# Routing of a two-layer expert kernel: logits with stationary weights on two column ranges, top two by eight-largest passes

## The diff under test

The route matmuls now hold the weights stationary, 64 columns from each chunk's start, and stream the 256 tokens: even chunks into partitions 0 to 63 of a bank and odd chunks into 64 to 127. VectorE copies the sum out and two matmuls with a folding matrix (two identities added) give the logits with tokens on partitions. GpSimd multiplies the norm's scale into the route weights once, so the copies of the transposed x are plain ones, of two chunks each. ScalarE runs a Sqrt on a constant before B, and an Exp after each of the two square roots. The top two are found by `V.max`, which gives the eight largest of a row: once on the logits, once on a key (rank weight in 1/64ths, plus one for the largest). The group's exponent and the difference of the two values are formed after the mask. The first one-hot matrix is made in two halves, by token tile, and the first gather reads them in that order. Copies of the gathered chunks come before the gates. Two of the sums of x into the accumulators move behind expert 0's second half. The diff leaves out declarations (CR is 64, `fold_r` 36 columns of `small`, four semaphores) and the changed count of the semaphore in phase C.

```diff
...
@@ -93,7 +94,7 @@
     common[:, C_TRI:C_ONES] = p[:, None] < p[None, :]
     common[:, C_ONES:C_SLOTID] = 1.0
     common[:, C_SLOTID:C_RANKW] = np.arange(T + CAP)
-    common[:, C_RANKW:C_THR] = EXPERTS - np.arange(EXPERTS)
+    common[:, C_RANKW:C_THR] = (EXPERTS - np.arange(EXPERTS)) / (2 * EXPERTS)
     common[:, C_THR:C_COMMON] = CAP * np.arange(1, MAX_ROUNDS + 1) + 0.5
 
     l0 = np.zeros((P, C0_SIZE), np.float32)
...
@@ -562,7 +568,8 @@
             every = A["bias"].rearrange("p (n k) -> p n k", k=GRID_W)
             pool.tensor_tensor(every, every, namask.unsqueeze(1).broadcast_to([P, BIAS_ROWS * HEADS, GRID_W]),
                                ALU.add).then_inc(s_biasm, 1)
-            route = w_route[:, :].rearrange("p (l c n) -> p l c n", l=2, c=DC)
+            route = w_route[:, 0:2 * DC * ROUTE].rearrange("p (l c n) -> p l c n", l=2, c=DC)
+            pool.memset(w_route[:, 2 * DC * ROUTE:], 0.0).then_inc(s_rw, 1)
             for l in range(2):
                 pool.dma_start(route[:, l, :, 0:GROUPS],
                                a["moe_w_rg"][l].rearrange("(p c) n -> p c n", p=P)).then_inc(s_load["route"], 16)
...
@@ -576,6 +583,12 @@
                            a["od_w_in"][0, :, 3072:3104].rearrange("(p c) n -> p c n", p=P)).then_inc(s_load["gates"], 16)
             pool.dma_start(b_gates[:, :], bcast(a["od_gate_bias"][0], 32)).then_inc(s_load["gates"], 16)
 
+            pool.wait_ge(s_load["route"], 128)
+            pool.wait_ge(s_load["gmoe"], 32)
+            each = w_route[:, 0:2 * DC * ROUTE].rearrange("p (k n) -> p k n", n=ROUTE)
+            pool.tensor_tensor(each, each, g_dealt[:, 0:2 * DC].unsqueeze(2).broadcast_to([P, 2 * DC, ROUTE]),
+                               ALU.mult).then_inc(s_rw, 1)
+
             for h in range(HEADS):
                 pool.wait_ge(s_rl, h + 1)
                 for t in range(TT):
...
@@ -609,12 +622,12 @@
                     act.wait_ge(s_load["gmoe"], 32)
                     for p in (2, 3):
                         act.wait_ge(s_xTp, 4 * n + p + 1)
-                        for k in range(2):
-                            c = 2 * p + k
-                            nc.scalar.activation(xnT_of(n)[:, c, :], bank(p)[:, k * T:(k + 1) * T], ACT.Copy,
-                                                 scale=g_norm(n)[:, c:c + 1]).then_inc(s_xTa, 1)
+                        nc.scalar.copy(xnT_of(n)[:, 2 * p:2 * p + 2, :],
+                                       bank(p).rearrange("p (c t) -> p c t", c=2)).then_inc(s_xTa, 1)
                 act.wait_ge(s_ms, n + 1)
                 nc.scalar.activation(small[:, 12:14], small[:, 10:12], ACT.Sqrt).then_inc(s_rt, 1)
+                if n % 2:
+                    nc.scalar.activation(small[:, 81:82], ones[:, 0:1], ACT.Exp)
                 act.wait_ge(s_rs, n + 1)
 
             def inv_rms(t):
...
@@ -733,6 +746,8 @@
             copy_probsT(5)
             copy_probsT(6)
             copy_probsT(7)
+            act.wait_ge(s_load["cst"], 16)
+            nc.scalar.activation(small[:, 80:81], ones[:, 0:1], ACT.Sqrt)
 
             moe("B", 0)
 
...
@@ -846,12 +861,16 @@
 
                 def copy_bank(p):
                     dve.wait_ge(s_xTp, 4 * n + p + 1)
+                    if n % 2:
+                        V.tensor_copy(xnT_of(n)[:, 2 * p:2 * p + 2, :],
+                                      bank(p).rearrange("p (c t) -> p c t", c=2)).then_inc(s_xTv, 1)
+                        return
                     for k in range(2):
                         c = 2 * p + k
                         V.tensor_scalar(xnT_of(n)[:, c, :], xT_bank(n, p)[:, k * T:(k + 1) * T], g_norm(n)[:, c:c + 1],
                                         None, ALU.mult).then_inc(s_xTv, 1)
 
-                if n:
+                if n == 2:
                     dve.wait_ge(s_load["gmoe"], 32)
                 copy_bank(0)
                 copy_bank(1)
...
@@ -884,7 +903,10 @@
                 s = ms[l]
                 st = M["st"]
                 norm(2 * l + 1)
+                dve.wait_ge(s_lp, l + 1)
+                V.tensor_copy(M["Ss"], bank(6)[:, 0:T]).then_inc(s_lpc, 1)
                 dve.wait_ge(s_load["route"], 128)
+                dve.wait_ge(s_load["gmoe"], 32)
                 dve.wait_ge(s_load["cst"], 16)
                 dve.wait_ge(s["logits"], l + 1)
                 for t in range(TT):
...
@@ -896,7 +918,6 @@
                 link(V.reduce_max(gm, lg, AX))
                 gmb = gm.unsqueeze(2).broadcast_to([P, TT, GROUPS])
                 ge = st[:, 0:8].rearrange("p (t g) -> p t g", t=TT)
-                V.tensor_tensor(ge, lg, gmb, ALU.subtract).then_inc(s["gsub"], 1)
 
                 w = [M["work"][:, j * 64:(j + 1) * 64] for j in range(8)]
                 w4 = [v.rearrange("p (t g e) -> p t g e", t=TT, g=GROUPS) for v in w]
...
@@ -909,46 +930,41 @@
                 join(2)
                 link(V.reduce_max(st[:, 10:12], g1, AX))
 
-                for t in range(TT):
-                    V.tensor_scalar(g2[:, t], g1[:, t], st[:, 10 + t:11 + t], NEG, ALU.is_lt, ALU.mult).then_inc(dvc, 1)
-                join(2)
+                link(V.tensor_tensor(g2, g1, st[:, 10:12].unsqueeze(2).broadcast_to([P, TT, GROUPS]), ALU.is_lt))
                 for t in range(TT):
                     le = L3[:, t, GROUPS:ROUTE].rearrange("p (g e) -> p g e", g=GROUPS)
-                    V.tensor_tensor(w4[2][:, t], le, g2[:, t].unsqueeze(2).broadcast_to([P, GROUPS, PER_GROUP]),
-                                    ALU.add).then_inc(dvc, 1)
+                    V.scalar_tensor_tensor(w4[2][:, t], g2[:, t].unsqueeze(2).broadcast_to([P, GROUPS, PER_GROUP]), NEG, le,
+                                           ALU.mult, ALU.add).then_inc(dvc, 1)
                 join(2)
                 oh = [M["oh"][:, j * 64:(j + 1) * 64].rearrange("p (t e) -> p t e", t=TT) for j in range(2)]
                 m3 = M["mask"].rearrange("p (t e) -> p t e", t=TT)
 
-                def top(src, vmax):
-
-                    link(V.reduce_max(vmax, src, AX))
-                    for t in range(TT):
-                        V.scalar_tensor_tensor(w3[4][:, t], src[:, t], vmax[:, t:t + 1], rankw,
-                                               ALU.is_equal, ALU.mult).then_inc(dvc, 1)
-                    join(2)
-                    link(V.reduce_max(st[:, 12:14], w3[4], AX))
-
-                def one_hot(j):
-                    for t in range(TT):
-                        V.tensor_scalar(oh[j][:, t], w3[4][:, t], st[:, 12 + t:13 + t], None,
-                                        ALU.is_equal).then_inc(dvc, 1)
-
-                top(w3[2], st[:, 16:18])
-                one_hot(0)
+                best = [M["work"][:, 8 * j:8 * j + 8] for j in range(4)]
+
+                for t in range(TT):
+                    V.max(best[t], w3[2][:, t]).then_inc(dvc, 1)
                 join(2)
-                link(V.scalar_tensor_tensor(w3[5], oh[0], NEG, w3[2], ALU.mult, ALU.add))
-                top(w3[5], st[:, 18:20])
-                for t in range(TT):
-
-                    V.scalar_tensor_tensor(m3[:, t], w3[4][:, t], st[:, 12 + t:13 + t], oh[0][:, t],
-                                           ALU.is_equal, ALU.add).then_inc(s["mask"], 1)
-                one_hot(1)
-                V.tensor_tensor(st[:, 20:22], st[:, 18:20], st[:, 16:18], ALU.subtract).then_inc(s["esub"], 1)
+                for t in range(TT):
+                    V.scalar_tensor_tensor(w3[4][:, t], w3[2][:, t], best[t][:, 1:2], rankw,
+                                           ALU.is_ge, ALU.mult).then_inc(dvc, 1)
                 join(2)
-
+                for t in range(TT):
+                    V.scalar_tensor_tensor(w3[5][:, t], w3[2][:, t], best[t][:, 0:1], w3[4][:, t],
+                                           ALU.is_equal, ALU.add).then_inc(dvc, 1)
+                join(2)
+                for t in range(TT):
+                    V.max(best[2 + t], w3[5][:, t]).then_inc(dvc, 1)
+                join(2)
+                key = M["work"][:, 16:32].rearrange("p (t k) -> p t k", t=TT)
+                V.tensor_tensor(m3, w3[5], key[:, :, 1:2].broadcast_to([P, TT, EXPERTS]), ALU.is_ge).then_inc(s["mask"], 2)
+                for j in range(2):
+                    V.tensor_tensor(oh[j], w3[5], key[:, :, j:j + 1].broadcast_to([P, TT, EXPERTS]), ALU.is_equal).then_inc(dvc, 1)
+                join(2)
                 dve.wait_ge(s["mask"], 2)
                 link(V.tensor_scalar(w3[6], m3, 1e4, -1e4, ALU.mult, ALU.add))
+                V.tensor_tensor(ge, lg, gmb, ALU.subtract).then_inc(s["gsub"], 1)
+                value = M["work"][:, 0:16].rearrange("p (t k) -> p t k", t=TT)
+                V.tensor_tensor(st[:, 20:22].unsqueeze(2), value[:, :, 1:2], value[:, :, 0:1], ALU.subtract).then_inc(s["esub"], 1)
                 dve.wait_ge(s["rank"], l + 1)
                 link(V.tensor_tensor(rk3, bank(4)[:, 288:352].rearrange("p (t e) -> p t e", t=TT), w3[6], ALU.add))
 
```

(69 more changed lines are left out.)

## The program it belongs to

```python
def hier_route(x2, w_rg, b_rg, w_re, b_re):
    T = x2.shape[0]
    pg = jax.nn.softmax((x2 @ w_rg).astype(jnp.float32) + b_rg.astype(jnp.float32), axis=-1)
    p_top, g_sel = lax.top_k(pg, 1)
    le = ((x2 @ w_re).astype(jnp.float32) + b_re.astype(jnp.float32)).reshape(T, MOE_GROUPS, MOE_EXPERTS_PER_GROUP)
    le_sel = le[jnp.arange(T), g_sel[:, 0]]
    pe = jax.nn.softmax(le_sel, axis=-1)
    v2, i2 = lax.top_k(pe, MOE_TOP_K)
    gate = p_top * v2 / jnp.sum(v2, axis=-1, keepdims=True)
    eid = g_sel * MOE_EXPERTS_PER_GROUP + i2
    return eid.astype(jnp.int32), gate

def reference(...):
    for layer in range(DEPTH):
        ...
        x = x + hier_moe(rms_norm(x, moe_norm[layer]), moe_w_rg[layer], moe_b_rg[layer], moe_w_re[layer],
                         moe_b_re[layer], moe_w_gate[layer], moe_w_up[layer], moe_w_down[layer])
    return x
```

## Where the time went without the edit

| what | value |
|---|---|
| median of 3 runs | 1161.43 us |
| the profiled execution | 1162.22 us |
| its span in the profile | 1160.4 us |
| TensorE busy | 879.7 us (76%) |
| TensorE weight loads busy | 510.6 us (44%) |
| VectorE busy | 237.3 us (20%) |
| ScalarE busy | 169.1 us (15%) |
| GpSimd busy | 41.5 us (4%) |
| chain that ended last | TensorE 48%, DMA 45%, VectorE 2%, ScalarE 1%, issue 1% |
| HBM read | 436.91 MB, 377 GB/s over the span |
| mean granted TensorE clock | 0.88 |

### Its profile

The page is one execution under the profiler, slowest core; times in us unless marked ns, Lnnn a source line. Parts: engine busy times, 40 slices in busy tenths (PEclk is TensorE's granted clock), DMA queues, the critical chain, the costliest instruction groups (busy, mean ns, idle before and its releaser), DMA issues.

```text
span 1160.4 us, 20228 instructions
## 1 busy us (share of the span) xinstructions
PE 879.7 (76%) x9135; PEld 510.6 (44%) x9135; DVE 237.3 (20%) x784; ACT 169.1 (15%) x459; POOL 41.5 (4%) x46
## 2 busy tenths in 40 slices
PE   9999995666576757566899999987575676666666
PEld 4454663434344434343544556644242443433343
DVE  2351421111012111110234435211110111111111
ACT  1141310101011101000224232211010110101011
POOL 1651000000000000000000000000000000000000
PEclk9999998879888887888999998988787787878789
DMA  9992999999999999999973258999999999999996
GB/s 347 336 324 99 380 428 425 429 425 429 426 428 426 426 429 424 429 426 425 393 292 118 100 227 353 383 424 429 426 428 426 426 428 425 430 425 427 426 426 271
DMA packets 46261, 439.26 MB, mean 379 GB/s; under 512 B 4640, under 2 KB 5888, under 8 KB 21344
## 3 DMA queue, kind: packets, MB, share of 16 engines
q1 hardware_dynamic: 43632, 433.96, 89.7%
q0 software_dynamic: 1088, 2.97, 1.1%
q10 hardware_dynamic: 1456, 1.04, 0.3%
HBM read 436.91 MB, written 1.05 MB: 377 GB/s over the span
## 4 chain that ended last, share of the span: by engine, by line
PE 48%; DMA 45%; another core or an unknown queue 2%; DVE 2%; ACT 1%; issue 1%; SPq 0%; POOL 0%; DVEq 0%
DMA mem<-in_moe_w_up 44%; PE psum L1311 43%; PE psum L1449 3%; PE psum L1441 1%; PE psum L1332 1%; DMA mem<-in_ev_w_in 1%; SPq L440 0%; DVE mem L962 0%; PE psum L1318 0%; ACT mem L645 0%; DVE mem L1112 0%; DVE mem L1108 0%; PE psum L1610 0%; PE psum L1376 0%
## 5 line engine op out<-in xcount | busy, mean ns | idle before, releaser
L1311 PE MATMUL psum<-mem 128*32 128x256 f32 (+3 forms) x7114 | 671.7, 438 | 258.8 <-DMA mem<-in_moe_w_up 226.2
L1311 PEld LDWEIGHTS psum<-mem 128*32 128x32 f32 (+2 forms) x7114 | 346.8, 132 | 554.9 <-issue 459.9
L1011 DVE TENSOR_TENSOR mem<-psum,mem 128x128 f32<-128x128 f32 x62 | 18.1, 291 | 645.6 <-ACT mem L659 645.6
L659 ACT ACTIVATE mem<-psum 128x128 f32<-128x128 f32 x62 | 17.2, 277 | 522.2 <-PE psum L1311 522.2
L1311 PE MATMUL psum<-mem,x 128*128 128x128 f32 (+1 forms) x576 | 71.5, 285 | 7.2 <-DVE mem L962 3.7
L1449 PE MATMUL psum<-mem 32*128 32x256 f32 x1024 | 73.3, 400 | 3.0 <-ACT mem L665 2.0
L1311 PEld LDWEIGHTS psum<-mem,x 128*128 128x128 f32 x576 | 69.5, 201 | 10.4 <-DVE mem L962 4.5
L1449 PEld LDWEIGHTS psum<-mem 32*128 32x128 f32 x1024 | 46.2, 184 | 30.7 <-issue 23.5
L970 DVE TENSOR_SCALAR mem<-cst,mem 128x128 f32<-128x128 f32 x124 | 37.2, 342 | 20.7 <-PE psum L1441 20.6
L665 ACT COPY mem<-psum 128x256 f32<-128x256 f32 x62 | 23.1, 372 | 95.2 <-PE psum L1311 95.2
L661 ACT COPY mem<-psum 128x256 f32<-128x256 f32 x62 | 23.1, 372 | 64.0 <-PE psum L1441 63.9
(11 more groups left out here) (168 smaller groups left out, 313.8 us busy)
## 6 DMA issues: line engine op xcount, KB each, us to landing
mem<-in_moe_w_gate SPq DMA_DIRECT2D x64, 2048.0 KB, 47.3
mem<-in_moe_w_up SPq DMA_DIRECT2D x64, 2048.0 KB, 48.0
mem<-in_moe_w_down SPq DMA_DIRECT2D x62, 2048.0 KB, 42.8
mem<-in_od_w_in SPq DMA_DIRECT2D x6, 2048.0 KB, 22.5
mem<-in_ev_w_in SPq DMA_DIRECT2D x3, 2048.0 KB, 19.4
mem<-in_ev_w_out SPq DMA_DIRECT2D x2, 2048.0 KB, 28.6
mem<-in_moe_w_down SPq DMA_DIRECT2D x4, 1024.0 KB, 41.9
mem<-in_od_w_out SPq DMA_DIRECT2D x2, 2048.0 KB, 20.0
```

The costliest lines, as they stand in the source:

```text
L659: nc.scalar.activation(M["sg"], bank(4)[:, 0:P], ACT.Silu).then_inc(s["silu"], 1)
L1011: link(V.tensor_tensor(M["h"], src, M["sg"], ALU.mult))
L1311: return nc.tensor.matmul(out_, lhsT, rhs, start=start, stop=stop)
```

## Measured

The kernel needs nearly the same time, 0.17% less.

| what | before | after |
|---|---|---|
| median | 1162.51 us (20 runs) | 1160.64 us (20 runs) |
| range of the runs | 1160.21 to 1164.37 us | 1157.89 to 1162.43 us |
| span of the profiled execution | 1160.4 us | 1159.1 us |
| mean granted TensorE clock | 0.88 | 0.884 |
| TensorE / VectorE / ScalarE / GpSimd busy | 879.7 / 237.3 / 169.1 / 41.5 us | 876.5 / 236.9 / 168.7 / 42.7 us |

The ratio after to before is 0.9983, with a 95% interval of 0.9976 to 0.9991. At 1162 us that is 2.0 us less (1.0 to 2.8). These runs of before lie about 1 us above the three known ahead of the prediction, so the ratio is the fair measure and not the difference to 1161.43.

What follows compares the result with a forecast made beforehand. The weight stream, idle during routing, was taken as the bound. Savings of 3 us per layer, counting 5.5 in all, less about 0.6 per layer for the clock, led to 1157.2 us, range 1154.6 to 1160.8.

Steps and rivals of the forecast that it cites:

- What bounds the kernel there: During routing the DMA engines idle, 2.5 us in layer 0, 4.2 in layer 1; routing time saved up to that counts.
- The saving at full clock: Routing in both layers: 3 us saved per layer, at most 2.5 counting in layer 0 and 3 in layer 1, 5.5 in all.
- The stretch from the first route matmul to VectorE taking the logits: Route matmuls, copy and fold in each layer: about 2.9 us instead of 4.3, 1.4 less.
- The stretch from the logits to the gather: 7.4 us before; top-two chain about 1.3 us shorter, and halved one-hots start the gather about 0.3 us earlier.
- the search: New top-two chain on VectorE, between logits and gather: about 1.3 us shorter.
- The clock, the step that failed: TensorE waits for the mask and the gather may start at half clock: about 0.6 us per layer charged.
- The way to end slower: Half clock through gather and first expert in both layers, some 5 us each against 3 gained: about 1165 us; slower 0.09.

## Looking back

### Why the prediction was right and where it was wrong

The main cause that only 2.0 us were gained: the new routing reaches the gather 2.6 us earlier in layer 0's experts and 2.3 us earlier in layer 1's, but TensorE's clock falls to 0.50 around it, and the slower gather gives 1.6 and 1.9 us of that back. With one dummy matmul of 640 columns ahead of the wait for the mask, and nothing else different from the changed kernel, the clock stayed at 1.00, the gather took 3.84 us instead of 5.46 and 5.69, and the kernel took 0.9956 of before (0.9939 to 0.9973), 5.1 us less, where the change alone took 0.9983.

- **What bounds the kernel there.** The prediction said that the weight stream is idle while the routing runs, so that a slot freed earlier reaches the end. This held. Over both layers the first slot came free 1.5 us earlier with the change and 5.7 us earlier with the dummy added (19.51 to 16.83 us and 19.88 to 16.84 us after the transposes began); the times fell by 2.0 and 5.1 us. In layer 0 the DMA share from 134 to 136 us, the heart of the idle time before, rose from 0.04 to 0.95 with the dummy: that idle time is used up.
- **The saving at full clock.** It forecast about 3 us a layer, of which at most 2.5 count in layer 0, 5.5 in all. At a clock of 1.00 the slot came free 2.68 and 3.04 us earlier, and the kernel gained 5.1 us. The sum held, but partly by luck, as two of its terms were off in opposite directions. The stretch from the first route matmul to VectorE taking the logits was to shrink from 4.3 to 2.9 us, 1.4 less; it took 3.4 us in both layers (4.3 and 4.6 before), 0.9 and 1.2 less. The matmuls, the copy and the fold took 2.02, 0.42 and 0.64 us, close to the forecast; some 0.3 us more passed in handing over between the engines, and the matmuls began 0.1 us later. The stretch from the logits to the gather was to shrink by 1.6 us; with the dummy it shrank by 1.9 in both layers, from 7.4 to 5.5. Within it the search was to save 1.3 us; with the old search put back it was 1.5 us.
- **The clock, the step that failed.** The prediction charged "about 0.6 us per layer" for it, 1.2 in all. The changed kernel's slot comes free 1.70 us later in layer 0 and 2.55 us later in layer 1 than with the dummy (18.53 against 16.83, 19.39 against 16.84), 4.25 us in all. In layer 1 it is more because the clock fell before the rank matmuls, and they took 2.31 us for 1.27. The mechanism was named, but its price was a guess, less than a third of the real one: the rows of before showed the fall at the narrow matmuls, and none of them was a gather at half clock to take a price from. A bound was at hand: if a gather of 3.84 us ran wholly at half clock, it would take 3.84 us more. It took 1.6 and 1.9 us more, about half of that.
- **The whole.** So 4.2 us less was forecast, 1157.2 from 1161.43 (its terms add up to 4.3), and 2.0 less was measured: the direction was right, the gain twice too large. More than 0.2%, which had a chance of 0.74, was not reached: the gain was 0.17% (0.09 to 0.24).
- **The way to end slower.** The forecast named one: half clock through the gather and the first expert in both layers. It did not come: the clock was back at 1.00 before the gather's end. Even with all sums of x taken away ahead of the mask, where TensorE waited 3.88 us for it, the first expert ran at full clock, and the slot was freed at 19.05 and 19.07 us after the transposes began, against 18.53 and 19.39 in the changed kernel. The one run without sums ahead of the mask still took 1163.05 us. The first slot does not account for that; in its trace the sums, now behind the first expert's second half, free the third slot 3.1 and 2.3 us later than in the changed kernel, and the DMA engines fall idle a second time.

The rival explanation was that the gather is slower by its new order of tiles and chunks. With that order and the dummy it took the old 3.84 us, so nothing of the loss is the order's.

The Trainium skill, "TensorE: Matmul & The Clock Gate", section "HAM oscillation — how this bites in real kernels", tells of this mechanism in a kernel whose matmuls wait between bursts: the wait brings the clock down, and the next burst begins at the lower rate. The traces here agree that a burst after a wait runs at 0.50, with the gather at 5.46 us for 3.84. They add that a wait is not the only way: in the kernel before, and with the old logits and the dummy, the clock fell during 32 instructions of 36 columns or about 1 us after them, with TensorE idle for 0.22 us at most.

That filling the wait keeps the clock is shown; what stays open is when exactly the clock falls. It was 0.50 somewhere in the routing of both layers before the change, after it and with no sums ahead of the mask, and in neither with dummies and the new logits. With the three sums put back, the same instructions ran at 0.54 in layer 0 (124 to 127 us) and at 1.00 in layer 1, and no wait there was longer than 0.60 us.

### What to carry to other kernels

A shorter chain on another engine leaves TensorE less to do ahead of its next burst, and the burst itself may then cost more. Look at the granted clock beside the duration of the first matmuls behind the shortened stretch, and price a possible fall by their time at full clock, not by a guess. Where the wait is short and known, matmuls on data already at hand, ending before the wait does, kept the clock here and were worth more than the change itself (3.1 us on top of its 2.0). Work moved out of a wait has to go somewhere: check which later step it now stands ahead of.

### What the runs showed of the hardware

- With a wait of 1.23 us the clock fell in both layers, about 2 us after its end in one and during it in the other, for over 3 and over 6 us. Filling that wait alone prevented both, although gaps of 0.60 and 0.52 us stayed.
- The sums of x take the same time at either clock. Before the change six instructions of 512 columns took 5.52 us in both layers, at 0.50 for part of the time in layer 0 and, as the window below shows, nearly throughout in layer 1; with the sums put back they took 5.41 us in layer 1 at 1.00. That is 0.90 to 0.92 us each, against 0.44 us for 512 columns in the dense matmuls ahead of the routing (16 in 7.03 us). The dummy of 640 columns, four instructions, took 1.26 us at 1.00, and 2.23 us where the clock was 0.50. Neighbouring columns of the sums lie 128 elements apart in x; those of the dummy lie in a row. That the stride is the limit was argued from the code and not isolated by a run. The Trainium skill, "SBUF — State Buffer", section "Door 1: The DMA port swizzle", says that accesses which leave a 16-byte line at each element pay for it; the 0.92 against 0.44 us agree with that.

The window of the kernel before, in layer 1's sums (stretch; length; busy us and instructions of TensorE, its weight loads, VectorE, ScalarE, GpSimd; granted clock, DMA share, GB/s):

```profile
713.00:718.00 5.00, 5.00 (x9) 2.15 (x9) 3.81 (x21) 1.49 (x2) 0.00 (x0) 0.50 1.02 433
```

- Sixteen instructions of 256 columns on two ranges of 64 columns took 2.02 us, 0.126 each. In the gather 128 columns take 0.12 us, so 256 would take 0.24, twice as much: this fits two ranges that run side by side. No run put all of them on one range.
